# Hybrid gMLP and mixture-of-experts layer: four small loads move from ScalarE's DMA queue to SyncE's

### Which function is being tuned?

```python
y = rmsnorm(x, norm_mix_g)
z = gelu(y @ w_in)                          # w_in 2048 x 4096
u, v = split(z)                             # 2048 columns each
v = rmsnorm(v, v_gain)
sv = einsum(w_s * causal, v) + b_s          # 8 heads, w_s 128 x 128 each, chunks of 128 tokens
h = x + (u * sv) @ w_out                    # w_out 2048 x 2048
y = rmsnorm(h, norm_ffn_g)
probs = softmax(y @ router_w)               # router_w 2048 x 16
idx, gw = best two of the best group, by probs + router_b
h = h + sum over idx of gw * ((silu(y @ w_gate[e]) * (y @ w_up[e])) @ w_down[e])
out = rmsnorm(h, final_g)
```

### What does the change do?

The four loads (`ws_raw`, `gain_bc`, `rw`, `rb`) are issued by SyncE, behind pieces 0, 1 and 2 of the weights. The transposes of `ws_raw` and their copies move from piece 0, slab 12, to piece 1, slab 8, and from banks 4 and 5 to banks 0 and 1.

```diff
--- before.py
+++ after.py
@@ -289,6 +289,14 @@
                       .then_inc(unit_loaded[j], 16)
                     if p == 0 and j < 3:
                         load_x(j + 1)
+                if p == 0:
+                    sp.dma_start(ws_raw, a_w_s[0].rearrange("h t s -> t h s")).then_inc(ws_loaded, 16)
+                if p == 1:
+                    sp.dma_start(gain_bc[:, :], a_v_gain.to_broadcast([P, D])).then_inc(gain_loaded, 16)
+                if p == 2:
+                    sp.dma_start(rw[:, :, :], router_w.rearrange("(k p) e -> p k e", p=P)).then_inc(router_loaded, 16)
+                    sp.dma_start(rb[:, 0, :], router_b.rearrange("(a e) -> a e", a=1).to_broadcast([P, E]))\
+                      .then_inc(router_loaded, 16)
 
             def load_unit(expert, unit):
                 dst = slot(slot_of(unit))
@@ -409,17 +417,6 @@
             for g in range(KD // 2):
                 act.wait_ge(x_scaled, g + 1)
                 nc.scalar.copy(act_hi[:, 2 * g:2 * g + 2, :], xg_t[:, g % 2, :, :]).then_inc(act_hi_ready, 1)
-                if g == 2:
-
-                    act.dma_start(ws_raw, a_w_s[0].rearrange("h t s -> t h s")).then_inc(ws_loaded, 16)
-                    act.dma_start(gain_bc[:, :], a_v_gain.to_broadcast([P, D])).then_inc(gain_loaded, 16)
-                    act.dma_start(rw[:, :, :], router_w.rearrange("(k p) e -> p k e", p=P)).then_inc(router_loaded, 16)
-                    act.dma_start(rb[:, 0, :], router_b.rearrange("(a e) -> a e", a=1).to_broadcast([P, E]))\
-                       .then_inc(router_loaded, 16)
-            for g in range(2):
-                act.wait_ge(ws_transposed, g + 1)
-                nc.scalar.copy(ws_t[:, 4 * g:4 * g + 4, :].rearrange("p h s -> p (h s)"), bank[4 + g][:, :])\
-                  .then_inc(ws_ready, 1)
 
             act.wait_ge(first_x_loaded, 16)
             for c in range(4):
@@ -442,6 +439,10 @@
 
             act.wait_ge(rinv_ready, 1)
             gelu_piece(0)
+            for g in range(2):
+                act.wait_ge(ws_transposed, g + 1)
+                nc.scalar.copy(ws_t[:, 4 * g:4 * g + 4, :].rearrange("p h s -> p (h s)"), bank[g][:, :])\
+                  .then_inc(ws_ready, 1)
             gelu_piece(1)
 
             act.wait_ge(z_ready, 8)
@@ -907,24 +908,22 @@
                     if g >= 4:
                         pe.wait_ge(x_scaled, g - 3)
                     transpose_pair(bank[4 + g % 4], x, g).then_inc(x_transposed, 1)
-                if k == 12:
-                    pe.wait_ge(ws_masked, 1)
-                    for g in range(2):
-                        pe.wait_ge(x_scaled, 5 + g)
-                        for h in range(4):
-                            last = T.transpose(bank[4 + g][:, h * P:(h + 1) * P], ws_raw[:, 4 * g + h, :],
-                                               ident[:, :])
-                        last.then_inc(ws_transposed, 1)
                 if k % 2 == 0:
                     pe.wait_ge(act_ready, k // 2 + 1)
                 pe.wait_ge(tile_split, k + 1)
                 project_slab(0, k)
             pe.wait_ge(x_scaled, KD // 2)
-            pe.wait_ge(ws_ready, 2)
             for k in range(KD):
+                if k == 8:
+                    pe.wait_ge(ws_masked, 1)
+                    pe.wait_ge(z_ready, 4)
+                    for g in range(2):
+                        for h in range(4):
+                            last = T.transpose(bank[g][:, h * P:(h + 1) * P], ws_raw[:, 4 * g + h, :], ident[:, :])
+                        last.then_inc(ws_transposed, 1)
                 pe.wait_ge(tile_split, KD + k + 1)
                 project_slab(1, k)
-            pe.wait_ge(z_ready, 4)
+            pe.wait_ge(ws_ready, 2)
             for k in range(KD):
                 pe.wait_ge(tile_split, 2 * KD + k + 1)
                 project_slab(0, k)
```

### What does the profiler show before the change?

One profiled execution on the slowest core, in us unless ns is written; L12 is line 12 of the kernel. 1 busy time (PEld: TensorE's weight loads), 2 busy tenths in 40 slices (PEclk: granted clock), 3 DMA queues, 4 the chain that ended last, 5 costly groups with the idle time before them and its releaser, 6 DMA issues.

```text
span 1276.1 us, 13384 instructions
## 1 busy us (share of the span) xinstructions
PE 1167.8 (92%) x5217; PEld 545.5 (43%) x5217; DVE 390.5 (31%) x589; ACT 155.5 (12%) x231; POOL 6.4 (1%) x26
## 2 busy tenths in 40 slices
PE   7699999999999999999988898999898899989886
PEld 5488888887333333333333233333233333333322
DVE  4577788776402121021112020211202020211123
ACT  1032001012110110101011010101010101010002
POOL 0000000000000000000000000000000000000000
PEclk9799999999999999999999999999999999999998
DMA  9655554596899999999999999999999999999995
GB/s 336 229 183 196 198 181 149 183 350 264 351 368 417 359 421 413 419 415 417 417 416 418 414 420 412 422 410 423 409 423 411 422 412 420 415 418 416 416 418 246
DMA packets 106709, 460.28 MB, mean 361 GB/s; under 512 B 9368, under 2 KB 10944, under 8 KB 90048
## 3 DMA queue, kind: packets, MB, share of 16 engines
q1 hardware_dynamic: 103296, 458.28, 90.6%
q10 hardware_dynamic: 3392, 1.71, 0.5%
HBM read 457.86 MB, written 2.10 MB: 360 GB/s over the span
## 4 chain that ended last, share of the span: by engine, by line
PE 76%; DMA 16%; DVE 3%; ACT 2%; ACTq 2%; issue 1%; SPq 0%; DVEq 0%
PE bank L1064 26%; PE bank L1105 17%; DMA ring<-in_moe_w_up 14%; PE bank L889 7%; PE bank L891 7%; PE bank L890 7%; PE bank L1040 6%; PE bank L1020 3%; ACTq L417 2%; DMA more_slots<-in_moe_w_up 1%; PE bank L1093 1%; DVE sil L821 1%; DVE sil L819 1%; ACT sil L506 1%; ACT sil L509 1%
## 5 line engine op out<-in xcount | busy, mean ns | idle before, releaser
L1064 PE MATMUL bank<-ring,xg 128*64 128x512 f32 x1664 | 402.9, 595 | 38.5 <-DMA ring<-in_moe_w_up 38.5
L1064 PEld LDWEIGHTS bank<-ring,xg 128*64 128x64 f32 x1664 | 126.3, 137 | 275.5 <-issue 241.1
L889 PE MATMUL bank<-w_hi,act_hi 128*128 128x512 f32 x384 | 153.8, 400 | 13.2 <-DVE w_lo L572 12.3
L891 PE MATMUL bank<-w_hi,act_lo 128*128 128x512 f32 x384 | 151.6, 395 | 0.0
L890 PE MATMUL bank<-w_lo,act_hi 128*128 128x512 f32 x384 | 151.4, 394 | 0.0
L1105 PE MATMUL bank<-ring,sil 128*64 128x512 f32 x640 | 140.0, 592 | 0.0
L793 DVE TENSOR_TENSOR acc<-acc,bank 128x512 f32<-128x512 f32 x136 | 85.8, 682 | 144.4 <-PE bank L1040 143.7
L572 DVE TENSOR_TENSOR w_lo<-ring,w_hi 128x1024 fp32r<-128x1024 f32 x96 | 117.7, 1226 | 3.3
L1064 PE MATMUL bank<-more_slots,xg 128*64 128x512 f32 x384 | 112.7, 592 | 1.1 <-DMA more_slots<-in_moe_w_up 1.1
L803 DVE COPY x_row<-bank 128x512 f32<-128x512 f32 x16 | 11.1, 691 | 308.5 <-PE bank L1020 307.4
L1040 PE MATMUL bank<-y,back 64*128 64x512 f32 x272 | 93.9, 635 | 0.0
(11 more groups left out here) (160 smaller groups left out, 470.9 us busy)
## 6 DMA issues: line engine op xcount, KB each, us to landing
ring<-in_moe_w_gate SPq DMA_DIRECT2D x112, 1024.0 KB, 18.3
ring<-in_moe_w_up SPq DMA_DIRECT2D x96, 1024.0 KB, 18.4
ring<-in_moe_w_down SPq DMA_DIRECT2D x80, 1024.0 KB, 20.2
more_slots<-in_moe_w_up SPq DMA_DIRECT2D x32, 1024.0 KB, 18.2
more_slots<-in_moe_w_down SPq DMA_DIRECT2D x32, 1024.0 KB, 17.6
ring<-in_a_w_in SPq DMA_DIRECT2D x31, 1024.0 KB, 5.3
ring<-in_a_w_out SPq DMA_DIRECT2D x16, 1024.0 KB, 5.4
more_slots<-in_moe_w_gate SPq DMA_DIRECT2D x16, 1024.0 KB, 17.9
```

Of the source, the lines that this page charges most:

```text
L889: T.matmul(dst, hi, wh, start=(k == 0), stop=False)
L891: last = T.matmul(dst, lo, wh, start=False, stop=(k == KD - 1))
L1064: ins = T.matmul(bank[c][at:at + TOK, :], xg[:, 2 * m + s, :], slot(slot_of(2 * m + up))[:, s * F + c * BANK:s * F + (c + 1) * BANK], star ...
```

### How fast was the old version?

| what | value |
|---|---|
| time, median of 3 runs | 1279.2 us (1278.59 to 1279.28) |
| span of the profiled execution | 1276.1 us |
| PE busy | 1167.8 us (92%) |
| DVE busy | 390.5 us (31%) |
| ACT busy | 155.5 us (12%) |
| DMA, mean over the span | 361 GB/s, 460.28 MB |
| chain that ended last | PE 76%, DMA 16%, DVE 3%, ACT 2%, ACTq 2% |

### Did it help?

Run time went down by 1.2%.

The kernel took 1265.18 us as the median of 4 runs (1262.31 to 1265.97), against 1279.24 us of the kernel before in the same comparison: a ratio of 0.9881, with a 95% interval of 0.9869 to 0.9893. That is 14.1 us less. The profiled execution has a time of 1264.89 us and a span of 1262.8 us, 13.3 us under the span of before.

What follows compares the result with a forecast made beforehand. The prediction took TensorE through the mixer and the expert-weight stream behind it as the bound. Removing 12.3 us of hole and 2.5 us of half clock gave 1279.2 - 14.8 = 1264.4 us; it predicted 1264.5 us, range 1261.5 to 1269.

Steps and rivals of the forecast that it cites:

- The hole of 12.3 us goes: Mixer: with the issues taken off ScalarE, TensorE's 12.3 us standstill waiting for w_lo disappears.
- Another 2.5 us go: Mixer, after the hole: 12 matmuls at half clock in 5 us would need about 2.5 us without the idle time.
- SyncE's issues of the four loads are hidden: Mixer: SyncE's next loads are gated anyway and lie ahead of use, so a few us of issue or transfer are hidden.
- The rival: Mixer: router's 64-byte pieces block SyncE 20 us or more, piece 3's weights come late: 1284 us; slower by over 0.2%: 0.03.
- VectorE opens no new wait: Mixer: VectorE stays near 2.7 us a slab against TensorE's 2.8 to 3.2, so it adds no wait.
- The mixer's saving is 14.8 us: Mixer: the 12.3 us hole and the 2.5 us at half clock together save 14.8 us.
- Transfers set the length of the expert part: Expert part: DMA share is 1.02 at 416 GB/s, so transfers set its length.
- The end follows the mixer by the same amount: Expert part: first loads wait for mixer slots, so the stream starts and ends earlier by the mixer's saving, 14.8 us.
- the reason of the 20.05 us: ScalarE's queue, mixer: the bias's issue waits behind three larger loads while the weights' queue fills the DMA engines; 20.05 us.

### Why was the prediction right, and which step missed?

The main cause of the gain is that ScalarE no longer stands in the issue of the router bias while VectorE and TensorE wait for its next copy. Before, that issue took 20.05 us, ScalarE's fourth copy of the high halves came at 41.69 us, and TensorE stood still for 12.3 us. The changed kernel took 1265.18 us against 1279.24 us. With only the 8 KB bias moved to SyncE's queue and the other three loads left where they were, the kernel took 1263.35 us against 1279.61 us before. With all four loads kept on ScalarE's queue but issued after it had emptied piece 0's banks it took 1263.50 us. With the transposes moved and no load moved it took 1280.79 us, as before.

The points of the prediction, one by one:

- The hole of 12.3 us goes. It held: TensorE's longest wait for VectorE in the mixer is now 0.8 us.
- Another 2.5 us go, because TensorE came back from the hole at half clock (0.50 granted from 45 to 50 us, 12 matmuls in 5 us). It held: the same stretch now has 24 matmuls at a granted clock of 1.00. The Trainium skill, "TensorE: Matmul & The Clock Gate", Part 1, says that the gate sets TensorE's rate by how busy it has been recently; the trace agrees, with 12.3 us idle, the level of 1.2 GHz behind it, and the level of 2.4 GHz where the idle time is gone.
- SyncE's issues of the four loads are hidden. It held: 2.41, 0.47, 0.47 and 3.90 us of issue, and no wait of TensorE for mixer weights. The longest issue is none of the four, but the load of weights right behind the spatial weights, 9.73 us, where no such issue took over 2.80 us before. The rival, that the router's small pieces block SyncE for 20 us and piece 3 comes late, had the block right in kind (3.90 us for the 8 KB bias) and too large by five times.
- VectorE opens no new wait. It missed, by 0.4 us. GpSimd now masks the spatial weights just as VectorE casts a slab; the cast took 1.64 us instead of 0.69, and TensorE waited 0.43 us behind it.
- The mixer's saving is 14.8 us. It was 15.65, measured at the first expert load. The surplus is in piece 0's start: the third group of transposes came at 14.83 us and not at 15.88, because TensorE's matmuls came to their full rate at 13.3 us and not at 15.9 us. This is 1.05 us; less the new 0.4 us it leaves 15.4 of the 15.65. The change doesn't act before 16.79 us, so the early start is the profiled execution's own. That it is kept is the change's: in the kernel with only the transposes moved, which still has the hole, the third group came 1.87 us earlier than before and the first expert load at the same time (257.83 against 257.84 us). With all four loads issued later by ScalarE that group came 0.28 us and the first expert load 15.18 us earlier than before, which leaves 14.9 us, near the sum.
- Transfers set the length of the expert part. It held from about 630 us on, where an item takes some 60.4 us, which is what an expert's 24 MB (25.2 million bytes) need at 416 GB/s. Up to there TensorE's items of 55.16 us set the pace. And TensorE has little to spare even late: 10.47 us of filling products in its last item made the span 6.8 us longer.
- The end follows the mixer by the same amount. This step missed: the span is 13.3 us shorter, so 2.3 us were given back. In the first items the loads wait for slots that TensorE frees. In the profile of the change the clock fell shortly between 340 and 360 us (0.91), and up to 440 us the transfers were 7 GB/s slower than over the same work before, 0.98 MB or 2.4 us at 416 GB/s, the rate from 700 to 1000 us. When the transfers took over, these bytes were late. The table has all the traces. The lead is how much earlier than in the kernel before a mark stands, ScalarE's `sil` of an expert item; the first is the one at 359.79 us of the kernel before, the later the one at 697.85 us.

| kernel | clock below 0.98 in one of the 20 us from 300 to 440 us | lead at the first mark, us | lead at the later mark, us | lost, us |
|---|---|---|---|---|
| the change | yes | 15.59 | 13.35 | 2.2 |
| router's two loads left on ScalarE | yes | 13.83 | 11.70 | 2.1 |
| the change, filling products in the last item | yes | 15.24 | 13.27 | 2.0 |
| only the transposes moved | yes | -0.03 | -2.02 | 2.0 |
| all four loads later on ScalarE | no | 15.14 | 14.90 | 0.2 |
| the bias alone moved | no | 17.03 | 16.39 | 0.6 |
| the change, filling products before the experts | no | 4.84 | 4.31 | 0.5 |

The kernel before has no such early fall. So an early fall goes with a loss of 2.0 to 2.2 us, and without one the end follows the mixer within 0.6 us. Later falls cost nothing that can be seen, as from about 630 us on the lead stays at 13.3 us through several of them in both traces. The change isn't needed for an early fall: the kernel with the transposes alone moved and its loads where they were before has one. What makes the clock fall so shortly is open, and so is that it causes all of the loss, as no run forced or removed a fall.

The two misses stand against each other: 0.8 us more in the mixer, 2.3 us less behind it. That leaves 13.3 us in the span and 14.1 us in the median, near the 14.8 us forecast; that the total came out so close is partly luck.

The prediction gave as the reason of the 20.05 us that three larger loads stand in front of the bias while the weights' queue fills the DMA engines. What makes the issue wait is known in part. In front of the bias stood an issue of 0.45 us for the spatial weights, 0.60 us for the norm weights and 1.68 us for the router weights. With the first two moved away the bias's issue took 10.91 us; with all three in front, but started 40 us later, when the mixer's loads no longer keep the DMA engines full, 7.35 us; on SyncE's queue behind the router weights 3.90 us, but 0.47 us there when the router weights were left on ScalarE. So there the router weights right in front make the issue long. In each of the seven traces with a long issue of the bias, on either queue, it ended 1.2 to 5.0 us before the router weights, in rows of 64 bytes, had landed. And it isn't a matter of the bias: behind the spatial weights, in rows of 512 bytes, SyncE took 9.73 us to issue a load of weights. These fit room in a queue that empties only as fast as the other loads let it, but that is argued from the durations; how much room a queue has, and whether it counts pieces or bytes, wasn't tried. The Trainium skill, "DMA: Bandwidth & Descriptors", section "Issuing engines are not separate DMA queues", says that spreading issues over engines only saves the time to initiate a DMA, usually small beside the DMA itself. Here the measurement decides: 20.05 us of issue against 24.0 us to land 8 KB.

### What carries over to other kernels?

An engine that computes on the critical path shouldn't issue several loads in a row while another queue keeps the DMA engines full. The load that blocked here was the smallest, 8 KB behind a load in rows of 64 bytes, and moving that one alone gave the whole gain (1263.35 us). Look in the chain of waits for the time of an issue, not for its bytes or its landing. And ask how late the blocked engine may be: with only the router's two loads on ScalarE, 10.91 us of block cost TensorE 1.3 us, and with all four 20.05 us cost 12.3. A block may also move to another engine, as the 9.73 us of SyncE did here, and cost nothing where nothing is computed behind it.

### What did the runs show of the hardware?

An issue on ScalarE's queue took from 0.45 us, for 512 KB of spatial weights, to 22.07 us, for the 8 KB bias behind three other loads, and ScalarE did no copy meanwhile.

VectorE and GpSimd got in each other's way. In the kernel after, GpSimd's masking and VectorE's cast began together:

```profile
34.33 1.10 POOL L377 TENSOR_SCALAR_AFFINE_SELECT z<-z 128x1024 f32<-128x1024 f32 x1 [32.79 <-DMA z<-in_a_w_s]
...
34.34 1.64 DVE L571 CAST w_hi<-ring 128x1024 fp32r<-128x1024 f32 x1 [0.72 <-PE bank L892]
```

The cast takes 0.69 us elsewhere. Which of the two is late depends on which began first. In the run with the loads issued later by ScalarE the masking began 0.08 us behind a cast and took 1.57 instead of 1.10 us, and the subtraction that makes `w_lo`, which began while it ran, took 2.00 instead of 1.23 us. With the bias alone moved the masking began 0.14 us behind such a subtraction and took 2.04 us, and the subtraction its 1.23 us. The Trainium skill, "SBUF — State Buffer", section "Who interferes with whom", says that VectorE and GpSimd share a pair of ports as an exclusive lock, which casts and operations with two inputs in SBUF can both want; the trace agrees, with 0.95 us added to the cast. In the kernel before this cost nothing, as VectorE was idle in the hole when the masking ran.
